# Feed-forwards with seven products: weight sums on VectorE, late rows and parts in another order

**Profiler page.** The page is one execution under the profiler, slowest core; times in us unless marked ns, Lnnn a source line. Parts: engine busy times, 40 slices in busy tenths (PEclk is TensorE's granted clock), DMA queues, the critical chain, the costliest instruction groups (busy, mean ns, idle before and its releaser), DMA issues. The chain is left out here.

```text
span 3915.7 us, 69698 instructions
## 1 busy us (share of the span) xinstructions
PE 3405.7 (87%) x29922; PEld 2714.7 (69%) x29922; DVE 2579.9 (66%) x3593; ACT 1285.5 (33%) x2061; POOL 290.9 (7%) x251
## 2 busy tenths in 40 slices
PE   2999899999747777769999999989977989999996
PEld 1888677887236767637777777767735767777774
DVE  7565455652556555545877777767786587777776
ACT  2211222223534343323422222235465443222222
POOL 0000000000000000000311111020000021111110
PEclk9999999999879999989999999999968999999998
DMA  4233311232652322132111111110000211111111
GB/s 180 100 112 115 128 55 43 79 104 71 237 151 68 79 52 68 47 127 87 59 49 49 50 64 49 38 45 33 18 12 1 68 62 49 49 49 49 49 49 54
DMA packets 150350, 278.55 MB, mean 71 GB/s; under 512 B 9116, under 2 KB 81964, under 8 KB 149788
## 3 DMA queue, kind: packets, MB, share of 16 engines
q1 hardware_dynamic: 134748, 244.53, 19.0%
q10 hardware_dynamic: 15296, 29.57, 2.1%
HBM read 228.15 MB, written 45.65 MB: 70 GB/s over the span
## 5 line engine op out<-in xcount | busy, mean ns | idle before, releaser
L2517 PE MATMUL PS<-ffn_x_high,ring_b_wh 128*128 128x512 f32 x1120 | 438.1, 391 | 5.3 <-DVE ffn_slots_again L248 5.0
L2518 PE MATMUL PS<-ffn_x_low_again,ring_b_wh 128*128 128x512 f32 x1120 | 437.2, 390 | 0.0
L2759 DVE SCALAR_TENSOR_TENSOR xT<-xT,PS 128x1024 f32<-128x1024 f32 (+1 forms) x320 | 368.5, 1163 | 5.1
L248 DVE TENSOR_TENSOR ring_a_wl<-ring_a_raw,ring_a_wh 128x1024 fp32r<-128x1024 f32 x72 | 88.2, 1226 | 340.0 <-ACT ring_a_wh L245 339.8
L2525 PE MATMUL PS<-ffn_hid_high,ffn_down_high 128*128 128x512 f32 x640 | 255.5, 399 | 39.1 <-DVE xT L2759 36.1
L245 ACT ACTIVATE ring_a_wh<-ring_a_raw 128x1024 fp32r<-128x1024 f32 x72 | 76.1, 1058 | 571.0 <-PE PS L282 546.9
L2742 DVE TENSOR_TENSOR xT<-xT,PS 128x512 f32<-128x512 f32 x280 | 188.1, 683 | 105.3 <-PE PS L2519 103.6
L2527 PE MATMUL PS<-ffn_hid_high,ffn_down_raw_again 128*128 128x512 f32 x640 | 250.4, 391 | 0.0
L2526 PE MATMUL PS<-ffn_hid_low,ffn_down_high 128*128 128x512 f32 x640 | 250.0, 391 | 0.0
L2517 PEld LDWEIGHTS PS<-ffn_x_high,ring_b_wh 128*128 128x128 f32 x1120 | 211.5, 189 | 50.7 <-DVE ffn_slots_again L248 5.9
L2518 PEld LDWEIGHTS PS<-ffn_x_low_again,ring_b_wh 128*128 128x128 f32 x1120 | 211.3, 189 | 44.4
(11 more groups left out here) (514 smaller groups left out, 7851.6 us busy)
## 6 DMA issues: line engine op xcount, KB each, us to landing
ffn_down_raw<-in_ffn_down SPq DMA_DIRECT2D x40, 512.0 KB, 3.5
norm_e_t<-in_ada SPq DMA_DIRECT2D x32, 512.0 KB, 3.7
ring_a_raw<-in_in_o SPq DMA_DIRECT2D x32, 512.0 KB, 4.3
ring_b_raw<-in_ffn_up SPq DMA_DIRECT2D x58, 256.0 KB, 4.3
ring_b_wl_again<-in_ffn_up SPq DMA_DIRECT2D x56, 256.0 KB, 4.2
scan_tin<-scan_in SPq DMA_DIRECT2D x9, 1536.0 KB, 8.8
scan_in<-um SPq DMA_DIRECT2D x20, 641.0 KB, 9.8
ring_a_raw<-in_in_e SPq DMA_DIRECT2D x24, 512.0 KB, 3.6
```

The costliest lines, as they stand in the source:

```text
L2517: nc.tensor.matmul(out, wh[:, k, :], xh[:, o, k], start=k == 0, stop=False)
L2518: nc.tensor.matmul(out, wh[:, k, :], xl[:, o, k], start=False, stop=False)
L2759: nc.vector.scalar_tensor_tensor(x, x, ALPHA if q == N_PLAIN else 1.0, out, ALU.mult, ALU.add)\
```

**Timings so far.**

| | before |
|---|---|
| time, median of 3 | 3908.89 us |
| profiled execution | 3917.45 us, span 3915.7 us |
| TensorE matmul busy | 3405.7 us (87%) |
| VectorE busy | 2579.9 us (66%) |
| ScalarE busy | 1285.5 us (33%) |
| GpSimd busy | 290.9 us (7%) |
| first feed-forward | about 1855 to 2562 us of the span |
| second feed-forward | about 3160 to 3880 us |
| one inner tile, 1989 to 2020 | 31.0 us: TensorE busy 30.2, VectorE 23.23, ScalarE 8.17, GpSimd 5.51; granted clock 1.00 |
| 3230 to 3770 | 540 us: TensorE busy 521.59, VectorE 406.62, GpSimd 87.91; granted clock 1.00 |

**Task.**

```python
D_FF = 2816
DEEPNORM_ALPHA = float((2 * DEPTH_2) ** 0.25)

def _swiglu(x, w1, w3, w2):
    return (jax.nn.silu(x @ w1) * (x @ w3)) @ w2
...
        x = _layernorm(DEEPNORM_ALPHA * x + 0.5 * _swiglu(x, ffn1_w1[l], ffn1_w3[l], ffn1_w2[l]),
                       ln1_g[l], ln1_b[l])
        m = _mixer(x, w_in[l], kv_norm_g[l], w_uk[l], w_uv[l], gmlp_ln_g[l], gmlp_ln_b[l],
                   gmlp_ws[l], gmlp_bs[l], w_out[l], topk)
        x = _layernorm(DEEPNORM_ALPHA * x + m, ln2_g[l], ln2_b[l])
        x = _layernorm(DEEPNORM_ALPHA * x + 0.5 * _swiglu(x, ffn2_w1[l], ffn2_w3[l], ffn2_w2[l]),
                       ln3_g[l], ln3_b[l])
```

**Patch.** The four weight sums of an inner tile are made by VectorE inside its own order of work, for the tile that follows, and the GpSimd block is gone. In the first inner tile all rows T1, T2, T4 are made by VectorE before the plain gates and T3 later; the parts are cut in the order T2, weights 0 and 1, T1, weights 2, T3, weights 3, T4; the down blocks come later. In every inner tile ScalarE cuts the weights before its silu, and VectorE cuts the down weights one product earlier. In the last tile the last two down weights and the first half of the hidden values are cut before the tile's end, with other places for its down blocks, and the tail waits for each half of the tokens by itself.

```diff
@@ -2289,7 +2289,8 @@
             TAIL_BANKS = (0, 1, 3, 4)
             FIRST_LATE = KF - 4
             BLOCKS_AFTER = {q: (1, 1, 2, 1, 2, 1, 0) for q in QUADS}
-            BLOCKS_AFTER[N_PLAIN] = (0, 0, 1, 2, 2, 1, 2)
+            BLOCKS_AFTER[N_PLAIN] = (0, 0, 0, 2, 2, 2, 2)
+            BLOCKS_AFTER[KF - 1] = (1, 1, 2, 1, 1, 0, 2)
             LOW_ORDER = (B11, B21, None, B22, T2, T1, T3, T4)
             biased_in = head.bias is not None
 
...
@@ -2318,6 +2319,9 @@
 
             def combined_at(q, i):
                 return combined.base + 7 * (q - N_PLAIN) + i
+
+            def t_count(o, i):
+                return KH * (T1, T2, T4, T3).index(o) + i + 1
 
             def rows_at(o):
                 return 4 * LOW_ORDER.index(o)
@@ -2394,6 +2398,8 @@
                     return x_row(0 if o in (B11, B21) else 1, i if o in (B11, None) else KH + i)
 
                 def hid_at(u, c):
+                    if c == 0 and u == KF - 1:
+                        return xh[:, T1, 0], xl[:, T1, 0]
                     if c and u >= KF - 2:
                         n = u - (KF - 2)
                         return xh[:, B11, n], xl[:, B11, 2 + n]
@@ -2451,34 +2457,6 @@
                                         .then_inc(out_stored.h, 16)
                             sp.wait_ge(out_stored.h, out_stored.base + 16 * KD)
 
-                    @block.gpsimd
-                    def _(pool):
-                        def sums(q):
-                            done = sums_done.base + 4 * (q - N_PLAIN)
-                            pool.wait_ge(raw_in[q % 2].h, raw_in[q % 2].base + 64 * ((q - N_PLAIN) // 2 + 1))
-                            a11, a12, a21, a22 = (slot(q, w) for w in ("A11", "A12", "S3", "A22"))
-                            s1, s2, s4 = (slot(q, w) for w in ("S1", "S2", "S4"))
-                            await_slot(pool, q, "S1")
-                            nc.gpsimd.tensor_tensor(s1, a21, a22, ALU.add).then_inc(sums_done.h, 1)
-                            await_slot(pool, q, "S2")
-                            pool.wait_ge(sums_done.h, done + 1)
-                            nc.gpsimd.tensor_tensor(s2, s1, a11, ALU.subtract).then_inc(sums_done.h, 1)
-                            nc.gpsimd.tensor_tensor(a21, a11, a21, ALU.subtract).then_inc(sums_done.h, 1)
-                            await_slot(pool, q, "S4")
-                            pool.wait_ge(sums_done.h, done + 2)
-                            nc.gpsimd.tensor_tensor(s4, a12, s2, ALU.subtract).then_inc(sums_done.h, 1)
-
-                        sums(2)
-                        for i in range(KH):
-                            pool.wait_ge(t_made.h, t_made.base + 2 * i + 2)
-                            nc.gpsimd.tensor_tensor(row_source(T4, i), x_row(0, KH + i), row_source(T2, i), ALU.subtract)\
-                                .then_inc(t_pooled.h, 1)
-                        for i in range(KH):
-                            nc.gpsimd.tensor_tensor(row_source(T3, i), x_row(1, KH + i), x_row(1, i), ALU.subtract)\
-                                .then_inc(t_pooled.h, 1)
-                        for q in range(3, KF):
-                            sums(q)
-
                     @block.tensor
                     def _(pe):
                         def plain(t, c):
@@ -2558,11 +2536,13 @@
 
                         n0 = block_count(KF)
                         pe.wait_ge(down_low.h, down_low.base + KF)
-                        pe.wait_ge(hid_low.h, hid_low.base + gate_count(KF - 1, 1))
-                        pe.wait_ge(updated.h, updated.base + n0)
                         for i in range(2 * KD):
                             c, m = divmod(i, KD)
-                            if i >= 4:
+                            if m == 0:
+                                pe.wait_ge(hid_low.h, hid_low.base + gate_count(KF - 1, c))
+                            if i == 2:
+                                pe.wait_ge(combined.h, combined_at(KF - 1, 7))
+                            elif i >= 3:
                                 pe.wait_ge(updated.h, updated.base + n0 + i - 3)
                             down(range(FIRST_LATE, KF) if c else range(KF - 2, KF), m, c, bank(TAIL_BANKS[i % 4]))\
                                 .then_inc(blocks_done.h, 1)
@@ -2629,19 +2609,21 @@
                             x_part((None, B22)[k // KH], k % KH, KD + k)
                         plain_silu(0, 0)
                         plain_silu(1, 0)
-                        for o in (T2, T1):
+
+                        def row_parts(o):
                             for i in range(KH):
-                                act.wait_ge(t_made.h, t_made.base + 2 * i + 2)
+                                act.wait_ge(t_made.h, t_made.base + t_count(o, i))
                                 x_part(o, i, rows_at(o) + i)
-                        plain_silu(0, 1)
+
+                        row_parts(T2)
                         cut(number(N_PLAIN, 0))
                         cut(number(N_PLAIN, 1))
-                        for o in (T3, T4):
-                            for i in range(KH):
-                                act.wait_ge(t_pooled.h, t_pooled.base + (KH if o == T3 else 0) + i + 1)
-                                x_part(o, i, rows_at(o) + i)
+                        row_parts(T1)
+                        plain_silu(0, 1)
                         cut(number(N_PLAIN, 2))
+                        row_parts(T3)
                         cut(number(N_PLAIN, 3))
+                        row_parts(T4)
                         plain_silu(1, 1)
                         act.wait_ge(prod.h, prod.base + 4 * N_PLAIN)
                         for c in range(2):
@@ -2655,10 +2637,13 @@
                                     act.wait_ge(prod.h, prod.base + n + 1)
                                     act.wait_ge(hid_low.h, hid_low.base + (gate_count(q - 1, 0) if q > N_PLAIN else 4))
                                     nc.scalar.activation(unit(0), two(up_bank(q, 0)), ACT.Copy).then_inc(copied.h, 1)
+                                cut(n + 4)
                                 if i == 4:
                                     act.wait_ge(combined.h, combined_at(q, 5))
                                     nc.scalar.activation(unit(0), unit(0), ACT.Silu).then_inc(silu_done.h, 1)
-                                cut(n + 4)
+                                    if q == KF - 1:
+                                        cut_down(KF - 2)
+                                        cut_down(KF - 1)
                                 if q == N_PLAIN and i == 1 and biased_in:
                                     act.wait_ge(x_low.h, x_low.base + 4 * len(LOW_ORDER))
                                     for m in range(KD):
@@ -2666,16 +2651,17 @@
                                                              bias=head.bias(m, 0)).then_inc(biased_rows.h, 1)
                                 if i == 2 and q < KF - 1:
                                     cut_down(q - 1)
+                                if i == 5 and q == KF - 1:
+                                    hidden_high(q, 0, 0)
                                 if i == 6:
                                     act.wait_ge(combined.h, combined_at(q, 7))
                                     nc.scalar.activation(unit(1), unit(1), ACT.Silu).then_inc(silu_done.h, 1)
-                                    act.wait_ge(blocks_done.h, blocks_done.base + block_count(q + 1))
-                                    hidden_high(q, 0, 0)
+                                    if q < KF - 1:
+                                        act.wait_ge(blocks_done.h, blocks_done.base + block_count(q + 1))
+                                        hidden_high(q, 0, 0)
                                     if q == KF - 2:
                                         act.wait_ge(prod.h, prod.base + number(KF - 1, 0) + 1)
                                     hidden_high(q, 1, 1)
-                        cut_down(KF - 2)
-                        cut_down(KF - 1)
 
                         def biased(c):
                             t, w = MAIN_CHUNKS[c]
@@ -2737,6 +2723,26 @@
                             dve.wait_ge(hid_high.h, hid_high.base + gate_count(u, c))
                             high, low = hid_at(u, c)
                             low_part(two(low), unit(n), two(high)).then_inc(hid_low.h, 1)
+
+                        def weight_sums(q, which):
+                            if q >= KF:
+                                return
+                            done = sums_done.base + 4 * (q - N_PLAIN)
+                            dve.wait_ge(raw_in[q % 2].h, raw_in[q % 2].base + 64 * ((q - N_PLAIN) // 2 + 1))
+                            a11, a12, a21, a22 = (slot(q, w) for w in ("A11", "A12", "S3", "A22"))
+                            s1, s2, s4 = (slot(q, w) for w in ("S1", "S2", "S4"))
+                            if 1 in which:
+                                await_slot(dve, q, "S1")
```

(75 more changed lines are left out.)

**Forecast.** In both feed-forward stages TensorE was taken to set the pace, interrupted by short waits. Gains: inner tiles 31, less 5 already counted, starts 9, ends 8, making 43, plus 5 of unstretched VectorE work: 48 us, so 3861 us, range 3848 to 3882.

**Effect.** The kernel now needs 1.2% less time.

The changed kernel takes 3864.06 us (median of 4 runs, 3856.43 to 3866.14), the kernel before 3911.31 us (4 runs) beside it: the ratio is 0.9877, 95% interval 0.9858 to 0.9896, so 1.2% faster. The forecast was 3861 us, range 3848 to 3882.

What follows compares the result with a forecast made beforehand.

Steps and rivals of the forecast that it cites:

- The inner tiles: Inner tiles of both feed-forwards: the first update ends about 1.9 us earlier, recovering about 31 of TensorE's 36.1 us of waits.
- 26 us: All inner tiles: 31 us expected back, less 5 because the 5.6 us xT wait at the start was already counted.
- the step that they cost nothing: Inner tiles: VectorE, busy 23.2 us of a 31.0 us tile, has room for all four sums, 2.8 us.
- slower case: Inner tiles: sums ahead of cuts and updates make TensorE wait 1 us more per tile, giving 3930 us; slower 0.04.
- The starts: First inner tile and work ahead: about 9 us from late blocks and row order, plus 5 from unstretched VectorE work.
- two waits around the first inner tile: First inner tile: about 9 us back from the 5.6 us xT wait and the 5.0 us wait for cuts.
- 5 more from VectorE work ahead of it: Ahead of the first tile: GpSimd no longer stretches VectorE work; 5 us, an estimate without a row of its own.
- the late blocks: First inner tile: later down blocks, with the new row order, recover about 9 us of waits for xT and cuts.
- The ends: Both feed-forward ends: 8 us back of the 12.3 us TensorE waits for the low parts of the last down weights.
- the forecast backlog: Tails: once TensorE starts at once, VectorE's backlog of updates holds it, so 8 of 12.3 us come back.
- the total of 48 us: Whole kernel: 31 - 5 + 9 + 8 = 43 us, and 5 more from unstretched VectorE work, 48 us gained.

**Why the prediction was right, and which of its terms missed.**

**The inner tiles: right, and the main cause.** The prediction held that TensorE's wait of 0.80 us in each inner tile came from VectorE's late update, and that the new order would remove it. In 17 tiles of each feed-forward the time fell from 527.0 to 511.9 and 511.5 us, 30.6 us in all and so nearly two thirds of the 48.2 us that the feed-forwards gained. With only ScalarE's weight cut put ahead of its silu in the kernel before, the tile fell from 31.00 to 29.92 us and the time from 3911.27 to 3870.23; with only VectorE's down cut one product earlier, to the same 29.92 us and 3866.95. With the whole new order and the sums on GpSimd it is 29.92 us too, while the sums moved alone, in the old order, left it at 30.76. The main cause of the gain is the order in which ScalarE and VectorE do what they did before, not the move of the sums; with the sums on GpSimd either half of the new order is enough.

**The size of it.** 26 us were forecast for all inner tiles once the wait at the second start is left out; tiles 3 to 20 gave 32.4 us. A removed wait of 0.80 us gave up to 1.08 us of tile, as the last section shows.

**The sums on VectorE: the step that they cost nothing failed.** The prediction counted 2.8 us of sums a tile against 7.8 us that VectorE had free. With the new order and the sums back on GpSimd the tile takes 29.92 us, not 30.05 to 30.09, and the two feed-forwards 8.4 us less. Free time on average is not free time in the right place: in one tile of the changed kernel two sums stand between the combines and an update that ends at 2008.2 us, and TensorE starts the block that needs it at 2008.36, 0.27 us behind the start of the matmul ahead in place of 0.23, and the next one 0.31 us behind that. In the old order the sums on VectorE did help, 31.00 to 30.76 us and 3902.92 us, since there they replaced a wait for GpSimd and stretched operations. The prediction's slower case, 1 us more per tile, did not come: even in the old order the sums took 0.24 us off the tile.

**The starts: mis-sized, with one step that failed.** The prediction expected 9 us from two waits around the first inner tile and 5 more from VectorE work ahead of it that GpSimd no longer stretches; 5.9 came in place of 14: 6.3 in the first feed-forward, and 4.6 less 4.9 in the second. The stretch ahead of the first products gained 0.5 and 4.6 us, no more than the waits of 0.60 and 4.45 us for the first weight cuts that are gone, so of the 5 us nothing shows there. VectorE's work did get shorter (the low parts of four rows took 6.51 us and take 2.74), but it has the sums and all rows to make as well.

In the second feed-forward the tile behind the first product took 4.9 us longer, as TensorE's wait for the update grew from 5.63 to 9.58 us. The failed step is that the late blocks would remove this wait. In both kernels ScalarE biases x for 8.4 us there, and VectorE waits 7.46 us for it before and 7.06 after. But the update that began 0.6 us behind the end of that wait now begins 6.0 us behind it, with a down cut, three combines and two sums ahead of it, and VectorE comes to the hidden values' low parts 9.8 us behind the first product in place of 7.3. So what TensorE gained ahead it gave back. With the blocks at their old places the wait fell to 4.16 us, another of 5.20 us arose, and the tile got 1.7 us shorter (one run); with the biasing spread over four products it got 1.1 us shorter, with the sums on GpSimd 0.1. None is the whole cause. VectorE's backlog is the reading that is left (8.9 us more than in the first feed-forward); cutting it was not tried, and the cause stays open to that extent.

**The ends: right in size, the backlog seen in one of two.** The prediction expected 8 us back of 12.3 us of waits for the last down weights, as VectorE's backlog of updates would hold the tail. The waits of 6.17 us ahead of each tail fell to 0.79; they stayed at 6.17 in the three runs that left the last tile as it was. The first tail took 2.8 us more, and TensorE's wait for VectorE's updates in it grew from 0.22 to 1.73 us, the forecast backlog; in other traces with the same tail it took 1.3 to 1.6 us more. The second tail, with what follows, took 1.8 us less. Tile 21, now without its wait, and tail together gave 2.6 and 7.2 us, 9.8 for a forecast of 8.

That the total of 48 us was hit to within 1 us is luck: starts short by 8 us met inner tiles and ends that gave 8 more. Of the 53 us between the two profiled executions, 5 are the variation of untouched stages.

**What to carry to other kernels.**

Follow the late operation back on its own engine in program order: a wait of a fraction of a microsecond that comes back in every tile was undone by swapping two statements, and the operations taken off another engine were not needed for it. Waits that stand one behind another in a line that is late by less than either of them do not add; take one away and measure before taking the other. Where work is moved to an engine that is busy 75% of a tile, ask which operations of that engine stand behind it and who waits for them. And when a start gets faster, look at what was queued behind it.

**What the runs showed of the hardware.**

**A short wait of TensorE costs more than its length.** In the kernel before, the start of the block behind the 0.80 us wait lay 1.19 us behind the start of the matmul ahead of it, where 0.227 us is the usual distance, and the next ones 0.31, 0.24 and 0.23 us apart. Together the tile lost 1.08 us (31.00 less 29.92). The granted clock was 1.00 in these stretches, the 2.4 GHz level, with and without the wait. In tile 2 of the second feed-forward, with its waits of 2.47 and 9.58 us, it was 0.85. TensorE: Matmul & The Clock Gate, in the Trainium skill, tells in § What's actually happening of two states of 1.2 and 2.4 GHz, idle time leading to the lower one; a mean between the two is what a stretch that has part of both shows.

**GpSimd stretches some of VectorE's operations.** The down cut reads two SBUF tensors. It took 2.06 us beside a GpSimd sum in the kernel before and 1.22 us without one, at its new place or with the sums moved away. Three combines in a row, which read one tensor from SBUF and one from PSUM, took 2.01 us with a GpSimd sum beside them and 2.01 us in the changed kernel. The Trainium skill's SBUF — State Buffer, § Who interferes with whom, says that a VectorE instruction with two SBUF inputs contends with a GpSimd instruction that reads SBUF, and one with a single SBUF input, outside the 2-port modes, does not; the trace agrees. The stretch by itself did not hold the tile up: with it still in place (2.05 us) and ScalarE's order changed, the tile was at 29.92 us.

**Moving work between the two.** Perfetto Trace Analysis, in the Trainium skill, § Optimizing Scalar/DVE Operations, warns that moving operations between VectorE and GpSimd might not help, as they share an SBUF read port. Here it helped by 0.24 us a tile in the old order and cost 0.13 to 0.17 in the new one.
